# A ring of eight expert slots: given back slot by slot in place of pairs

## The chip, the core and the metric

The kernel runs on one core of a Trainium2 chip. A core has TensorE (matrix products and transposes into PSUM), VectorE, ScalarE, GpSimd and SyncE, each with an instruction queue of its own, and 16 DMA engines that move data between HBM and the on-chip memory SBUF. The engines agree through semaphores: an instruction adds to one when it ends, another waits until it has reached a constant. The metric is the device time of one launch in microseconds, taken as the median of several runs.

## The reference

One step of a decoder layer for a prompt of 1024 tokens and for eight single sample tokens: a mixer (retention and windowed attention) and then PEER, a product-key mixture of experts, which the change touches:

```python
def block(xb):                                   # 128 tokens
    qh = (xb @ w_pq).reshape(PEER_BLOCK, PEER_HEADS, 2, PEER_HALF)
    sc = jnp.einsum('thcq,hckq->thck', qh, sub_keys).astype(F32)
    ...
    top_s, top_pos = lax.top_k(cand, PEER_TOPK)  # 16 experts for each of 8 heads
    eidx = jnp.take_along_axis(cidx, top_pos, axis=-1)
    g = jax.nn.softmax(top_s, axis=-1)
    u = jnp.take(peer_u, eidx, axis=0)
    a = jax.nn.gelu(jnp.einsum('thkd,td->thk', u, xb).astype(F32), approximate=False)
    vsel = jnp.take(peer_v, eidx, axis=0)
    return jnp.einsum('thk,thkd->td', (g * a).astype(xb.dtype), vsel)
```

For each token and head 16 experts out of 16384 are picked; each has a row u and a row v of 1024 floats, which lie side by side in one table `uv` of 8 KB rows.

## The kernel before

Three parts run one after the other: the conditioning tables, the eight sample tokens, and then `layer`, which takes the prompt in T = 8 tiles of 128 tokens. The time after about 415 us belongs to `layer`.

In `layer`, the expert loop runs over N = 64 heads of tiles (`n`, eight heads for each tile), each with TOPK = 16 experts, which are taken in GROUPS = 8 groups of GRP = 2. For one expert of one head, every one of the 128 tokens needs another row of `uv`: one indirect DMA, issued by GpSimd (line 933), gathers 128 rows of 8 KB, 1 MB, into one slot of `ring`. The ring has RING = 8 slots, so expert `s` of a head lies in slot `s % 8`. What happens to a slot:

- VectorE (line 1638) waits until the slot has landed (`s_g[r]`), multiplies its u half with the tokens and sums: one dot product for each token. After both slots of a group it adds to `s_dot`.
- ScalarE waits for `s_dot`, applies gelu to both (line 1106), multiplies with the gates (1109), and scales the v half of both slots in place (1113); then it adds to `s_dg`.
- TensorE waits for `s_dg` and turns the v halves with eight 128 x 128 transposes for each slot (line 1348), which add up in the PSUM pair `psA` over all experts of a tile.
- After the 16 transposes of a group TensorE adds one to `s_free` (line 1352). GpSimd waits on `s_free` before the first gather of a group (line 944) and issues the second without a wait.

GpSimd does nothing else in the loop; before a head's first gather it waits also for the expert numbers (`s_top`, line 940). VectorE waits for the full count of `s_free` where it reads a finished tile out of `psA` (lines 1642 and 1670). After the loop the eight sample tokens' experts go through the same slots, one gather for each token's 128 rows (lines 950 to 953).

Between the groups each engine carries out pieces of the next tile's front end (projections, retention, attention, output projection, queries, expert choice). A `Pace` object on each engine runs those pieces whose due number is reached after a group (`pace.upto(n * GROUPS + q)`), so the order of instructions of each engine is fixed in the program, and a group stands behind the pieces that precede it. The weights of these pieces come through a ring of NB = 4 chunks of 512 KB that SyncE loads (lines 816 and 819) as soon as TensorE has used the chunk four before.

Of the kernel before, what the change touches and what calls it, by code (L numbers as in the profile page):

```python
# [37 lines left out]
TOPK = 16  # L38
NK = 128
SLOTS = HP * TOPK  # L40
RING = 8
GRP = 2
# [532 lines left out]
def layer(nc, a, sem, psA, psS, psT, psO, ident, tabs, subk, sc_s, early):  # L575

    GROUPS = TOPK // GRP
    STEPS = HP * GROUPS
    N = T * HP
# [10 lines left out]
    def own(t):  # L590
        return t not in SECOND
# [39 lines left out]
    with ExitStack() as ctx:  # L631
# [138 lines left out]
        s_free = sem("ring_free")  # L770
# [159 lines left out]
        @block.gpsimd  # L930
        def _(pool):
            def gather(r, index):
                pool.indirect_dma_start(ring[r][:], None, a["uv"],  # L933
                                        bass.IndirectOffsetOnAxis(ap=index, axis=0)).then_inc(s_g[r], 16)

            pool.memset(va, 1.0).then_inc(s_init, 1)
            pool.memset(state[:], 0.0).then_inc(s_init, 1)
            pool.memset(gretT[:], 1.0).then_inc(s_init, 1)
            for n in range(N):
                pool.wait_ge(s_top, n + 1)  # L940
                for s in range(TOPK):
                    j = n * GROUPS + s // GRP
                    if s % GRP == 0 and j >= RING // GRP:
                        pool.wait_ge(s_free, j - RING // GRP + 1)
                    gather(s % RING, expert[n % 2][:, s:s + 1])

            pool.wait_ge(s_xl, 32 * HP)
            pool.tensor_copy(expT[:], expT_f[:]).then_inc(s_sxT, 1)
            pool.wait_ge(s_sxT, 1)
            for b in range(B):  # L950
                if b % GRP == 0:
                    pool.wait_ge(s_free, N * GROUPS - RING // GRP + b // GRP + 1)
                gather(b, expT[:, b:b + 1])

        @block.scalar
# [174 lines left out]
        def _(pe):  # L1130
# [194 lines left out]
            def peer_scores(n):  # L1325
                pe.wait_ge(s_TA, 5 * (n // HP) + 5)
                if n >= 1:
                    pe.wait_ge(s_scc, n)
                pe.matmul(psO[0][:, 0:2 * NK], qT[:, n % HP, :], subk[:, n % HP, :],
                          start=True, stop=True).then_inc(s_sc, 1)  # L1330
# [5 lines left out]
            for n in range(N):  # L1336
                t, h = n // HP, n % HP
                for q in range(GROUPS):
                    if q == 0 and h == 0 and t >= 1:
                        pe.wait_ge(s_yT, t)  # L1340
                        for k in range(KT):
                            last = pe.transpose(psA[:, k * P:(k + 1) * P], yT[:, k, :], ident[:])
                        last.then_inc(s_yb, 1)
                        pe.wait_ge(s_out, t)
                    pe.wait_ge(s_dg, n * GROUPS + q + 1)
                    for s in range(q * GRP, q * GRP + GRP):
                        for k in range(KT):
                            last = pe.matmul(psA[:, k * P:(k + 1) * P],  # L1348
                                             ring[s % RING][:, D + k * P:D + (k + 1) * P], ident[:],
                                             start=(h == 0 and s == 0 and k % 4 == 0), stop=False, is_transpose=True,  # L1350
                                             skip_group_check=True)
                    last.then_inc(s_free, 1)
                    if q == 5 and n + AHEAD < N:
                        peer_scores(n + AHEAD)
                    pace.upto(n * GROUPS + q)

            pe.wait_ge(s_yT, T)
            for k in range(KT):
                last = pe.transpose(psA[:, k * P:(k + 1) * P], yT[:, k, :], ident[:])
            last.then_inc(s_yb, 1)  # L1360
            for b in range(B):
                pe.wait_ge(s_dgs, b + 1)
                for half in range(2):
                    last = pe.matmul(psS[0:B, half * 512:half * 512 + 512], coef[:, b, :],
                                     ring[b][:, D + half * 512:D + half * 512 + 512],
                                     start=(b == 0), stop=(b == B - 1), skip_group_check=True)
# [3 lines left out]
        def _(dve):  # L1370
            steps = [0]

            def step(ins):
                steps[0] += 1
                ins.then_inc(s_ch, 1)
                dve.wait_ge(s_ch, steps[0])

            def restart():
                dve.sem_clear(s_ch)
                steps[0] = 0  # L1380
# [223 lines left out]
            def choose_next(part, n):  # L1604
                u = n % 2
                if part == 1:
                    dve.wait_ge(s_scc, n + 1)
                choose(part, P, sc, delta[u], expert_f)
                if part == 2:
                    dve.sem_inc(s_scu, 1)  # L1610
                if part == 7:
                    dve.tensor_copy(expert[u][:], expert_f[:]).then_inc(s_top, 1)

            def gates(n):
                u = n % 2
                dve.wait_ge(s_ge, n + 1)
                step(dve.reciprocal(gsum[u][:, 1:2], gsum[u][:, 0:1]))
                dve.tensor_scalar(gate_h[u][:], gate_h[u][:], gsum[u][:, 1:2], None, ALU.mult).then_inc(s_gn, 1)
# [12 lines left out]
            for n in range(N):  # L1631
                t, h, u = n // HP, n % HP, n % 2
                restart()
                for q in range(GROUPS):
                    for s in range(q * GRP, q * GRP + GRP):
                        r = s % RING
                        dve.wait_ge(s_g[r], (n * (TOPK // RING) + s // RING) * 16 + 16)
                        last = dve.tensor_tensor_reduce(ring[r][:, 0:D], ring[r][:, 0:D], h2[t % 2][:], 1.0, 0.0,  # L1638
                                                        ALU.mult, ALU.add, dot[:, s:s + 1])
                    last.then_inc(s_dot, 1)  # L1640
                    if q == 0 and h == 0 and t >= 1:
                        dve.wait_ge(s_free, n * GROUPS)
                        if t + 1 < T and own(t + 1):
                            dve.wait_ge(s_T, 14 * (t + 1) + 1)
                            dve.wait_ge(s_owk, 16 * (t + 2))
                        else:
                            dve.wait_ge(s_oxm, 16 * (t + 1))
                        dve.tensor_tensor(yT, psA[:].rearrange("p (k i) -> p k i", k=KT),
                                          tabs[:, 5, :, B:B + 1].to_broadcast([P, KT, P]), ALU.mult).then_inc(s_yT, 1)
                    if n + 2 < N:  # L1650
                        choose_next(q, n + 2)
                    if q == 0 and h == 0 and t >= 1:
                        dve.wait_ge(s_xmid, 16 * t)
                        dve.wait_ge(s_yb, t)
                        dve.tensor_tensor(xmid[:], psA[:], xmid[:], ALU.add).then_inc(s_out, 1)
                    if q == 4 and n + 1 < N:
                        gates(n + 1)
                    if n == N - 2:
                        choose(q, ROWS_S, sc_s, delta_s, expert_s)
                        if q == GROUPS - 1:  # L1660
                            dve.sem_inc(s_tops, 1)
                            dve.sem_inc(s_gts, 1)
                    if n == N - 1 and q == 4:
                        dve.wait_ge(s_ges, 1)
                        step(dve.reciprocal(gsum_s[:, 1:2], gsum_s[:, 0:1]))
                        dve.tensor_scalar(gate_s[:], gate_s[:], gsum_s[:, 1:2], None, ALU.mult).then_inc(s_gts, 1)
                    pace.upto(n * GROUPS + q)

            restart()
            dve.wait_ge(s_free, N * GROUPS)  # L1670
            dve.tensor_tensor(yT, psA[:].rearrange("p (k i) -> p k i", k=KT),
                              tabs[:, 5, :, B:B + 1].to_broadcast([P, KT, P]), ALU.mult).then_inc(s_yT, 1)
            dve.wait_ge(s_xmid, 16 * T)
# [120 lines left out]
```

## Time and profile before

| | us |
|---|---|
| median of 3 runs | 3485.04 |
| lowest, highest | 3478.98, 3487.38 |
| the profiled execution | 3484.7 |
| its span, first to last instruction | 3482.9 |
| TensorE busy (matmul) | 2489.5 (71%) |
| VectorE busy | 2251.0 (65%) |
| ScalarE busy | 2041.1 (59%) |
| GpSimd busy | 1188.2 (34%) |

The profile is that of one execution; its own time is 1.8 us longer than the span. Busy time is an engine's share of the whole span; which engine or transfer holds up a stage is read from waits and from stretches of time. In the rows further down PE is TensorE's matmuls, DVE VectorE, ACT ScalarE, POOL GpSimd. "L1348" is line 1348 of the kernel. An indirect DMA's row on POOL is the time in which GpSimd makes its descriptors; the transfer itself follows.

### The profile page before, as it was taken

To read this page: it belongs to the slowest core of one execution; us is meant where nothing else is said; L and a number is where in the kernel's file an instruction comes from. 1 tells how busy PE (TensorE), PEld (TensorE's weight loads), DVE (VectorE), ACT (ScalarE), POOL (GpSimd) and SP (SyncE) were. 2 spreads that over 40 slices of the span, in tenths; PEclk is the share of its full clock that TensorE was granted. 3 is DMA by queue.
4 is the path that set the end of the run, shared out by engine and by line. 5 is a ranking of instruction groups with operands and counts; after the bars stand their busy time and mean duration, and the time that the engine had idled before them with its cause. 6 is when DMAs were issued, how large, how long until landed. Compare 5 with 4: busy or idle time off the path is not lost.

```text
span 3482.9 us, 35903 instructions
## 1 busy us (share of the span) xinstructions
PE 2489.5 (71%) x12243; PEld 1761.7 (51%) x12243; DVE 2251.0 (65%) x5362; ACT 2041.1 (59%) x3425; POOL 1188.2 (34%) x1054
## 2 busy tenths in 40 slices
PE   8878477778767677688776776787866776565555
PEld 2224245555554565555654664555654655555553
DVE  0132356666676876666877876666966877776774
ACT  0101147665595675665766865666856766665663
POOL 0000023334333343333333443433333434443443
PEclk9998688889988888899788888899888888766778
DMA  8746599999999999999999999999999999999997
GB/s 315 259 154 202 198 353 376 410 403 414 418 386 418 384 395 419 402 415 415 402 412 416 386 394 418 412 415 418 389 418 410 388 399 421 420 411 414 416 420 317
DMA packets 249207, 1326.03 MB, mean 381 GB/s; under 512 B 28352, under 2 KB 28848, under 8 KB 115648
## 3 DMA queue, kind: packets, MB, share of 16 engines
q0 software_dynamic: 149072, 1083.68, 76.1%
q1 hardware_dynamic: 99952, 240.05, 18.6%
q8 instruction: 97, 1.59, 0.2%
q14 instruction: 86, 0.70, 0.1%
HBM read 1309.55 MB, written 14.09 MB: 380 GB/s over the span
## 4 chain that ended last, share of the span: by engine, by line
DMA 36%; PE 21%; ACT 16%; DVE 14%; issue 4%; POOL 3%; POOLq 0%; DVEq 0%; PEldq 0%; ACTq 0%
DMA pr_ring<-uv,pr_expert 30%; PE pairA L1348 10%; ACT pr_ring L1113 8%; DVE pr_ring L1638 7%; PE pairS L1137 4%; POOL pr_ring L933 3%; PE pairS L1154 3%; ACT pr_act_h L1109 2%; DMA sb_w<-w_out 2%; DMA sb_w<-w_pq 2%; ACT L1106 1%; DMA sb_w<-w_in 1%; PE bank L1137 1%; ACT L1059 1%; ACT pr_act_h L1106 1%
## 5 line engine op out<-in xcount | busy, mean ns | idle before, releaser
L1348 PE MATMUL pairA<-sb_ident,pr_ring 128*128 128x128 f32 x8192 | 1289.9, 325 | 815.0 <-ACT pr_ring L1113 800.8
L933 POOL DMA_INDIRECT pr_ring<-uv,pr_expert x1024 | 1164.9, 1138 | 2007.4 <-PE pairA L1348 1679.3
L1638 DVE CUSTOM_DVE_ANT_0 pr_ring<-pr_ring,pr_h 128x1024 f32<-128x1024 f32 x1024 | 1242.1, 1224 | 698.2 <-DMA pr_ring<-uv,pr_expert 685.1
L1348 PEld LDWEIGHTS pairA<-sb_ident,pr_ring 128*128 128x128 f32 x8192 | 1161.8, 170 | 1018.1 <-ACT pr_ring L1113 958.7
L1113 ACT ACTIVATE pr_ring<-pr_ring,pr_act_h 128x1024 f32<-128x1024 f32 x1024 | 1120.2, 1141 | 16.7
L1106 ACT ACTIVATE pr_act_h<-pr_dot 128x2 f32<-128x2 f32 x512 | 104.0, 203 | 947.8 <-DVE pr_dot L1638 946.4
L1137 PE MATMUL pairS<-sb_w,pr_hT 128*128 128x512 f32 x560 | 273.3, 621 | 24.4 <-DMA sb_w<-w_in 17.0
L1109 ACT ACTIVATE pr_act_h<-pr_act_h,pr_gate_h 128x1 f32<-128x1 f32 x1024 | 245.8, 287 | 16.8
L1106 ACT ACT_TABLE_LOAD x130 | 166.8, 1283 | 11.5 <-DVE pr_dot L1638 9.3
L1137 PEld LDWEIGHTS pairS<-sb_w,pr_hT 128*128 128x128 f32 x560 | 104.6, 201 | 127.7 <-issue 100.6
L1137 PE MATMUL bank<-sb_w,pr_sp 128*128 128x512 f32 x336 | 157.9, 592 | 0.0
L1154 PE MATMUL pairS<-sb_w,pr_hT 128*128 128x512 f32 x256 | 124.4, 623 | 28.1 <-DMA sb_w<-w_pq 26.7
L1154 PE MATMUL pairS<-sb_w,pr_turned 128*128 128x512 f32 x256 | 126.0, 631 | 24.0 <-DMA sb_w<-w_out 21.3
L1137 PEld LDWEIGHTS bank<-sb_w,pr_sp 128*128 128x128 f32 x336 | 63.8, 190 | 80.5 <-issue 80.5
L1274 PE MATMUL pairS<-pr_kTva,pr_turned 64*128 64x512 f32 (+3 forms) x192 | 90.1, 581 | 10.6 <-DVE pr_st L1463 10.5
L164 PE MATMUL pairT<-ad_w,ad_cT 128*9 128x512 f32 x192 | 86.1, 603 | 10.0 <-DMA ad_w<-w_ada 10.0
L1154 PEld LDWEIGHTS pairS<-sb_w,pr_hT 128*128 128x128 f32 x256 | 48.0, 200 | 87.2 <-issue 43.7
L1154 PEld LDWEIGHTS pairS<-sb_w,pr_turned 128*128 128x128 f32 x256 | 48.9, 203 | 82.7 <-issue 44.7
L1638 DVE DVE_READ_ACCUMULATOR2_ANT pr_dot<- 128x1 f32 x1024 | 84.1, 82 | 0.0
L1092 ACT ACT_TABLE_LOAD x64 | 82.1, 1283 | 1.1
L1289 PEld LDWEIGHTS bank<-pr_kTva,pr_pt 128*128 128x128 f32 x504 | 76.8, 232 | 5.5 <-issue 2.8
L1289 PE MATMUL bank<-pr_kTva,pr_pt 128*128 128x65 f32 x504 | 77.6, 309 | 0.5 <-DVE pr_pt L1471 0.5
(308 smaller groups left out, 2105.3 us busy)
## 6 DMA issues: line engine op xcount, KB each, us to landing
sb_w<-w_in SPq DMA_DIRECT2D x140, 512.0 KB, 11.2
sb_w<-w_out SPq DMA_DIRECT2D x64, 512.0 KB, 9.9
sb_w<-w_pq SPq DMA_DIRECT2D x64, 512.0 KB, 11.5
ad_w<-w_ada SPq DMA_DIRECT2D x12, 2048.0 KB, 8.1
pr_ring<-uv,pr_expert POOLq DMA_INDIRECT x1024, 11.7
sb_wd<-w_in SPq DMA_DIRECT2D x7, 2048.0 KB, 9.2
pr_rows<-h SPq DMA_DIRECT2D x10, 512.0 KB, 7.3
de_kv<-k_sel SPq DMA_DIRECT2D x4, 1024.0 KB, 12.2
```

The lines of the kernel that those rows point to most:

```text
L164: last = pe.matmul(ps[c % 2][0:NC9, :], cT[:, k, :], w[c % WBUF][:, k, :], start=(k == 0), stop=(k == KT - 1))
L933: pool.indirect_dma_start(ring[r][:], None, a["uv"], bass.IndirectOffsetOnAxis(ap=index, axis=0)).then_inc(s_g[r], 16)
L1092: act.activation(gate_h[n % 2][:], delta[n % 2][:], ACT.Exp, accum_out=gsum[n % 2][:, 0:1]).then_inc(s_ge, 1)
L1106: act.activation(act_h[:, c], dot[:, c], ACT.Gelu).then_inc(s_gelu, 1)
L1109: last = act.activation(act_h[:, s:s + 1], act_h[:, s:s + 1], ACT.Identity, scale=gate_h[u][:, s:s + 1])
L1113: last = act.activation(ring[s % RING][:, D:2 * D], ring[s % RING][:, D:2 * D], ACT.Identity, scale=act_h[:, s:s + 1])
L1137: last = pe.matmul(out, lhs[:, k, :], w[i % NB][:, j, :], start=(k == 0), stop=(k == KT - 1))
L1154: last = pe.matmul(psS[:, j * 512:j * 512 + 512], lhs[:, k, :], w[i % NB][:, j, :], start=(k == 0), stop=(k == KT - 1))
L1274: last = pe.matmul(psS[:, c], aqT[e, h // 2, :], kT[e, h // 2, c], start=True, stop=True)
L1289: last = pe.matmul(out, pt[:, k * P:(k + 1) * P], va[:, k, h * VA:(h + 1) * VA], start=(k == 0), stop=(k == t))
L1348: last = pe.matmul(psA[:, k * P:(k + 1) * P], ring[s % RING][:, D + k * P:D + (k + 1) * P], ident[:], start=(h == 0 and s == 0 and k % 4 = ...
L1638: last = dve.tensor_tensor_reduce(ring[r][:, 0:D], ring[r][:, 0:D], h2[t % 2][:], 1.0, 0.0, ALU.mult, ALU.add, dot[:, s:s + 1])
```

## The change

TensorE adds one to `s_free` after the eight transposes of each slot, in place of one after the 16 of a group. GpSimd waits before each gather, from the ninth on, for the count that stands for the slot eight gathers earlier. The counts in VectorE's two waits and before the sample's gathers are in slots now. VectorE's and ScalarE's work stays in groups of two.

```diff
                 for s in range(TOPK):
-                    j = n * GROUPS + s // GRP
-                    if s % GRP == 0 and j >= RING // GRP:
-                        pool.wait_ge(s_free, j - RING // GRP + 1)
+                    if n * TOPK + s >= RING:
+                        pool.wait_ge(s_free, n * TOPK + s - RING + 1)
                     gather(s % RING, expert[n % 2][:, s:s + 1])
...
             for b in range(B):
-                if b % GRP == 0:
-                    pool.wait_ge(s_free, N * GROUPS - RING // GRP + b // GRP + 1)
+                pool.wait_ge(s_free, N * TOPK - RING + b + 1)
                 gather(b, expT[:, b:b + 1])
...
-                    last.then_inc(s_free, 1)
+                        last.then_inc(s_free, 1)
                     if q == 5 and n + AHEAD < N:
...
-                        dve.wait_ge(s_free, n * GROUPS)
+                        dve.wait_ge(s_free, n * TOPK)
...
-            dve.wait_ge(s_free, N * GROUPS)
+            dve.wait_ge(s_free, N * TOPK)
```

No instruction changes its place on any engine. On GpSimd, around the end of the first head and the start of the second, this stands in the program before (`ring_free` is `s_free`, `experts_chosen` is `s_top`, `pr_ring6` the ring's slot 6, `pr_expert0` the expert numbers of the even heads):

```order
L933 DMA pr_ring6<-uv,pr_expert0 128x2048 [waits ring_free]
L933 DMA pr_ring7<-uv,pr_expert0 128x2048
L933 DMA pr_ring0<-uv,pr_expert1 128x2048 [waits ring_free,experts_chosen]
L933 DMA pr_ring1<-uv,pr_expert1 128x2048
L933 DMA pr_ring2<-uv,pr_expert1 128x2048 [waits ring_free]
```

Every second gather goes out without a wait of its own. At the same place of GpSimd's program after the change:

```order
L933 DMA pr_ring6<-uv,pr_expert0 128x2048 [waits ring_free]
L933 DMA pr_ring7<-uv,pr_expert0 128x2048 [waits ring_free]
L933 DMA pr_ring0<-uv,pr_expert1 128x2048 [waits ring_free,experts_chosen]
L933 DMA pr_ring1<-uv,pr_expert1 128x2048 [waits ring_free]
L933 DMA pr_ring2<-uv,pr_expert1 128x2048 [waits ring_free]
```

Each gather has its wait on the ring; the order of the gathers is the same.

## Rows read from the trace of the kernel before

**Rows 1.** The page: TensorE's and others' busy time, DMA share in 40 slices

```profile
PE 2489.5 (71%) x12243; PEld 1761.7 (51%) x12243; DVE 2251.0 (65%) x5362; ACT 2041.1 (59%) x3425; POOL 1188.2 (34%) x1054
DMA  8746599999999999999999999999999999999997
```

**Rows 2.** Busy time by stretch: PE, PEld, DVE, ACT, POOL, clock, DMA share, GB/s

```profile
440.00:3440.00 3000.00, 2131.07 (x11234) 1630.77 (x11234) 2131.49 (x5095) 1976.34 (x3306) 1155.96 (x1016) 0.85 1.00 406
1250.00:1260.00 10.00, 7.34 (x45) 6.11 (x43) 6.66 (x15) 5.85 (x9) 3.62 (x4) 0.86 1.02 418
```

**Rows 3.** Line 933: idle time before it (us, times), time to landing

```profile
  PE pairA L1348: 1679.3, 467
...
DMA to landing us min/median/max: 5.4/11.7/22.9
```

**Rows 4.** Stretches with a DMA share under 0.95, columns as in rows 2

```profile
440.00:450.00 10.00, 5.04 (x33) 4.33 (x32) 9.40 (x29) 8.67 (x17) 3.82 (x5) 0.84 0.92 325
480.00:490.00 10.00, 9.92 (x30) 5.43 (x30) 0.00 (x0) 2.14 (x3) 1.88 (x2) 0.76 0.55 179
560.00:570.00 10.00, 4.30 (x18) 3.56 (x18) 8.96 (x22) 8.28 (x14) 1.22 (x2) 0.50 0.89 372
1000.00:1010.00 10.00, 7.84 (x55) 6.21 (x53) 9.58 (x23) 9.58 (x16) 6.26 (x5) 0.99 0.88 315
1200.00:1220.00 20.00, 11.40 (x50) 9.45 (x51) 19.13 (x51) 18.91 (x29) 4.48 (x5) 0.71 0.82 313
1430.00:1440.00 10.00, 6.35 (x37) 5.96 (x38) 9.00 (x21) 8.90 (x21) 3.74 (x3) 0.66 0.86 332
1960.00:1990.00 30.00, 22.88 (x134) 20.11 (x135) 27.02 (x70) 29.44 (x43) 9.91 (x10) 0.78 0.85 322
2030.00:2050.00 20.00, 16.55 (x105) 16.03 (x106) 18.77 (x42) 17.30 (x26) 8.88 (x8) 0.74 0.90 344
2520.00:2530.00 10.00, 8.39 (x74) 7.87 (x73) 8.23 (x17) 6.86 (x12) 6.32 (x6) 1.00 0.87 324
2730.00:2740.00 10.00, 9.38 (x54) 7.46 (x53) 8.77 (x22) 9.81 (x14) 3.30 (x3) 0.79 0.69 258
2800.00:2810.00 10.00, 7.95 (x69) 7.43 (x68) 9.16 (x18) 7.83 (x13) 6.09 (x5) 1.00 0.80 290
```

**Rows 5.** Timeline at 1203 us: start, us, engine, line; in brackets idle before

```profile
1203.67 3.68 PE L1348 MATMUL pairA<-sb_ident,pr_ring 128*128 128x128 f32 x16 [4.13 <-ACT pr_ring L1113]
...
1207.62 1.36 POOL L933 DMA_INDIRECT pr_ring<-uv,pr_expert  x1 [7.32 <-PE pairA L1348]
...
1209.29 0.94 POOL L933 DMA_INDIRECT pr_ring<-uv,pr_expert  x1 [0.30 <-issue]
```

**Rows 6.** Timeline at 1512 us, the same

```profile
1512.81 1.96 PE L1348 MATMUL pairA<-sb_ident,pr_ring 128*128 128x128 f32 x16 [0.50 <-ACT pr_ring L1113]
...
1515.05 0.94 POOL L933 DMA_INDIRECT pr_ring<-uv,pr_expert  x1 [3.22 <-PE pairA L1348]
```

**Rows 7.** The page: chain of work by line, and two costliest groups of instructions

```profile
DMA pr_ring<-uv,pr_expert 30%; PE pairA L1348 10%; ACT pr_ring L1113 8%; DVE pr_ring L1638 7%; PE pairS L1137 4%; POOL pr_ring L933 3%; PE pairS L1154 3%; ACT pr_act_h L1109 2%; DMA sb_w<-w_out 2%; DMA sb_w<-w_pq 2%; ACT L1106 1%; DMA sb_w<-w_in 1%; PE bank L1137 1%; ACT L1059 1%; ACT pr_act_h L1106 1%
L1348 PE MATMUL pairA<-sb_ident,pr_ring 128*128 128x128 f32 x8192 | 1289.9, 325 | 815.0 <-ACT pr_ring L1113 800.8
L933 POOL DMA_INDIRECT pr_ring<-uv,pr_expert x1024 | 1164.9, 1138 | 2007.4 <-PE pairA L1348 1679.3
```

**Rows 8.** The chain of work from 440 to 560 us: start, us, what

```profile
465.32 14.48 DMA sb_w<-w_in
...
543.08 3.68 PE pairA L1348 x32
```

**Rows 9.** Who waited for whom, 440 to 3440 us: total us, times, longest

```profile
PE pairS L1154 <- DMA sb_w<-w_pq: 26.7, 16, 2.6
PE pairS L1154 <- DMA sb_w<-w_out: 21.3, 15, 3.0
...
PE pairS L1137 <- DMA sb_w<-w_in: 17.0, 8, 3.4
```

## The prediction

> **What bounds the kernel now.** I read the page first, for shares and slices, then stretches of 3000 us and of 10 us, then the waits of GpSimd, then two short timelines, and last the waits for weight chunks. On the page no engine is busy more than 71% of the span, while the DMA line stands at 9 in every slice from the sixth to the last but one [rows 1]. The stretch from 440 to 3440 us, which is the expert loop with the next tile's front end woven into it, has a DMA share of 1.00 and 406 GB/s; a quiet stretch of 10 us inside it moves 418 GB/s [rows 2]. So the loop is bound by the bytes that the 16 DMA engines move, and most of those are the 1024 gathers of the ring. Nothing in TensorE, VectorE, ScalarE or GpSimd shortens the time by itself; only DMA engines that stand idle are time to be had.
>
> Second, who asks for those bytes. GpSimd waits 1679.3 us in 467 waits for TensorE to free a group, so in 467 of the 508 group waits (512 groups less the first four, which find the ring empty) the gather goes out as soon as its slots come free [rows 3]. The ring is always full; what varies is how much of it sits in the DMA queue. A gather takes 11.7 us in the median from issue to landing, and 5.4 us at the least [rows 3]: there is normally a stock of queued gathers in front of the DMA engines. An earlier issue into a queue that has a stock moves no byte earlier.
>
> Third, where the stock runs out. I cut 440 to 3440 us into 300 stretches of 10 us. In 55 the DMA share is below 1.00, together 40.5 us short of full; in 23 it is below 0.95, together 32.5 us short. Shown are the first, the last and nine between, those that touch as one stretch [rows 4]. In 21 of the 23 VectorE or ScalarE is busy for over 8.7 of the 10 us: pieces of the next tile's front end have been woven in and hold up the groups, the queued gathers drain, and the DMA engines wait for the next release.
>
> **What each part costs.** *The release by slot.* TensorE turns a group's two slots with 16 transposes in a row. In the slow form at 1203.67 us a group took 3.68 us and GpSimd's next gather began at 1207.62, 0.27 us after the group's end (1203.67 + 3.68 = 1207.35), having waited 7.32 us for it; the second gather followed after 0.94 to 1.36 us of work and 0.30 us of issue [rows 5]. In the fast form at 1512.81 the group took 1.96 us and the gather began 0.28 us after its end [rows 6]. All 8192 transposes are 1289.9 us busy [rows 7], which is 2.52 us for a group of 16. With the change the first slot is released after 8 of the 16, so its gather begins half a group earlier: 0.98 us in the fast form, 1.84 in the slow one, 1.26 us in the mean. The second slot comes free when the whole group did before. Its gather waits for that or for its predecessor (0.94 + 0.30 = 1.24 us), whichever is later, so it begins between 0.98 and 1.24 us earlier than before in these two forms. Both gathers of a pair therefore move by about half a group.
>
> *The waits on GpSimd.* There are 508 more waits for the ring in the loop and 4 more before the sample's gathers. Queued behind a waiting gather are only the gathers behind it, in the order they had; nobody else's work is on this engine in the loop. GpSimd works 1164.9 us on the 1024 gathers [rows 7] out of some 3000, so its own time is covered; were that cover gone, 508 waits at the 0.27 us that a release takes to arrive would be 137 us. In the loop the second slot's wait is normally over when the first gather has been issued, or costs the release's own way of 0.27 us, which ran before too. I put it at nothing, and the bounds at 0 and, on the 23 short stretches alone, 23 x 0.27 = 6 us.
>
> *The increments on TensorE.* 512 more increments, one in the middle of each group. The trace has no group with one in its middle, but it has two groups run back to back, with the increment of the first between them: 32 transposes in 3.68 us, 1.84 for each 16, against 1.96 for a group alone [rows 6, 8]. So an increment inside a row of transposes shows no price, and I take nothing. The other bound is that it breaks the row as the end of a group does: 1.96 - 1.84 = 0.12 us, 512 x 0.12 = 61 us of TensorE, of which the 10% count that the chain of work spends on these transposes [rows 7]: 6 us. The Trainium skill (TensorE: Matmul & The Clock Gate, section "The cost: per-tile semaphore tail") speaks against the change: each increment is said to add 26.3 ns, and one on the last tile to be enough, since matmuls finish in order. By it 512 increments would be an estimated 13.5 us of TensorE, and the sum below would be 3478 in place of 3465 if all of that were on the path; the back-to-back groups don't show it.
>
> *VectorE's two waits* for the whole ring (before the tile's sum is read) count slots in place of groups and end at the same transpose: nothing. *The sample's gathers* at the end wait for their expert numbers, not for the ring, and go out one behind the other: nothing.
>
> **The sum.** What can be saved is a short stretch's own shortfall, and no more than one earlier start in each: while one hold-up lasts, the pieces behind it start earlier too, so the head start counts once. Stretches that touch belong to one hold-up (1200 with 1210; 1960 to 1990; 2030 with 2040), which leaves 19. Eleven of them are short by 1.26 us or less and give all they have: 0.8 + 1.1 + 1.0 + 1.0 + 0.6 + 0.8 + 1.2 + 0.9 + 1.0 + 1.1 + 0.6 = 10.1 us. Eight are short by more and give one half group: 8 x 1.26 = 10.1 us. Together 20.2 us. The profiled execution took 3484.7 us, 1.8 more than its span of 3482.9 and 0.3 below the median of the three runs, so no shift is needed: 3484.7 - 20.2 = **3465 us**, 0.6% less. What is late next at these places is ScalarE and VectorE, which stay as loaded as they are.
>
> The bounds: at most all 40.5 us that any stretch is short, and 2 us more for shortfalls that the mean share hides, 3442. At least nothing, which is the case below.
>
> **Rivals.** *The hold-up simply moves.* In the short stretches ScalarE and VectorE are the full engines [rows 4]; if what ends the hold-up is their work and not the data, an earlier landing finds them busy, the ring stands full a little longer at the other end, and the DMA rows go idle one group later for the same time. Against it: when the hold-up is over the loop runs at the DMA's pace again, and bytes moved during it need not be moved after it. For it: several hold-ups span more than one turn of the ring (1960 to 1990 is 30 us). With a quarter of the sum left: 3480. Chance 0.27.
>
> *Waits and increments cost what their bounds say.* Then 6 us on GpSimd and 6 on TensorE come off the 20: 3477. For it speaks that no row shows an increment in mid-group; against it the 32 transposes in 3.68 us. Chance 0.05.
>
> *Gathers crowd out the weights* (the slower one). Weight chunks share the DMA engines with the gathers. TensorE waits 26.7 us in 16 waits for w_pq, 21.3 in 15 for w_out, 17.0 in 8 for w_in [rows 9], and on the chain of work 14.48 us of waiting for a w_in chunk stand ahead of the worst stretch, 480 to 490, where the share fell to 0.55 [rows 4, 8]. If gathers that go out 1.26 us sooner hold each of these 39 chunks back by as much, TensorE loses 39 x 1.26 = 49 us, and the groups queued behind on TensorE with it: 3484.7 - 20 + 49 = 3514. It decides once more than 20 of those 49 us (41%) become idle DMA time instead of time in which DMA moves gathers. The Trainium skill (DMA: Bandwidth & Descriptors, section "Queues, rings and completion order") says that each DMA engine takes turns between queues packet by packet, so that a longer gather queue takes no larger share of the turns; that speaks against this rival, and no row here shows the turns. From the rows alone: while TensorE waits for a chunk the DMA engines are moving that chunk or a gather, and 1.00 over the whole loop leaves little that could be lost. Chance 0.10.
>
> *The change doesn't do what it says:* not so; the order of GpSimd's gathers is as before and each from the ninth on has its own wait. No chance is given to it.
>
> **How the numbers follow.** Forecast 3465 (gain of 10.5 us or more): 0.58. Hold-up moves 0.27 and the bounds' costs 0.05, both within 10.5 us: 0.32. Crowding 0.10. A measurement of this kernel can tell about 0.3%, 10.5 us, from no change. The range runs from 3442, the bound of all idle time, to 3488, where the two cases of no change lie, with the upper end of the runs before (3487.4); outside are the crowding and some 5% below. Faster 0.58, same 0.32, slower 0.10.
>
> **What the profile after would show.** Right: GpSimd's waits for TensorE come some 1020 times and are shorter, with a first gather that begins in the middle of a group; the sum short of full over the 300 stretches falls from 40.5 to about 20 us, the rate over the loop rises from 406 to about 409 GB/s, and 1200 to 1220 and 2730 to 2740 show higher shares. If the hold-up moves, the gathers start earlier but the sum of shortfalls stays near 40. If weights are crowded out, TensorE's waits for w_pq, w_out and w_in rise from 65 us towards 110, and new stretches below 0.95 stand beside them. The forecast is wrong altogether if DMA is not what paces the loop: then the share would fall at an unchanged time, or the time would move without it.

## The result and the profile after

The changed kernel takes 3467.53 us in the median of five runs (3464.01 to 3471.95), the kernel before 3485.04 (five runs). The ratio is 0.9946 with a 95% interval of 0.9932 to 0.9961: 17.5 us, 0.5% less. The profiled execution of the change is the slowest of its five, 3471.95 us, with a span of 3470.1 us, 12.8 us under the span before. One run of the kernel before (4110 us) and one of a version with four ring slots (6946 us) lie far outside all other runs of their kernels and are left out of every time given here.

First the release itself, at the place of [rows 5], which is reached 1.4 us earlier now. The timeline of the changed kernel (start, us, engine, line; in brackets the idle time before and what ended it; TensorE's transposes are line 1346 now):

```profile
1202.27 3.67 PE L1346 MATMUL pairA<-sb_ident,pr_ring 128*128 128x128 f32 x16 [3.94 <-ACT pr_ring L1111]
...
1204.51 1.93 POOL L933 DMA_INDIRECT pr_ring<-uv,pr_expert  x1 [5.61 <-PE pairA L1346]
...
1206.75 0.94 POOL L933 DMA_INDIRECT pr_ring<-uv,pr_expert  x1 [0.30 <-issue]
```

The group of 16 transposes begins at 1202.27 and ends 3.67 us later, at 1205.94. The first gather starts at 1204.51, in the middle of it, where before it started 0.27 us behind its end. That is 1204.51 - 1202.27 = 2.24 us after the group's start in place of 1207.62 - 1203.67 = 3.95: 1.71 us of head start, close to the 1.84 that half of a slow group was put at. The second gather is 0.30 us behind the first, as before, and starts 4.48 us after the group's start in place of 5.62.

Who waits for that, from the list of GpSimd's idle time before line 933 (us in total, times), and the time from issue to landing:

```profile
  PE pairA L1346: 1701.5, 642
...
  issue: 128.7, 388
...
DMA to landing us min/median/max: 5.5/12.5/23.2
```

Against [rows 3] GpSimd still waits some 1700 us, in 642 pieces in place of 467: the ring is as full as it was. What changed is where a slot spends its time. A gather now takes 12.5 us in the median to land, 0.8 more than before. The DMA engines didn't get slower (the rates are below); the queue in front of them holds more.

And where the 12.8 us went. Stretches of the kernel before (columns as in [rows 2]), the second tile's projections and the rest of the loop:

```profile
440.00:620.00 180.00, 131.21 (x627) 87.77 (x626) 109.10 (x279) 113.15 (x183) 52.96 (x50) 0.87 0.95 364
620.00:3420.00 2800.00, 1987.82 (x10541) 1532.06 (x10542) 2012.22 (x4799) 1848.73 (x3100) 1095.30 (x961) 0.85 1.00 408
```

The second stretch ends at 3420 us because the changed kernel issues its last gather of the loop at 3419.8 us. The same two of the changed kernel, and the places of [rows 4] at 1200 and 1960 us:

```profile
440.00:620.00 180.00, 132.39 (x593) 87.75 (x594) 104.55 (x262) 106.41 (x173) 45.73 (x45) 0.85 0.93 355
620.00:3420.00 2800.00, 2003.53 (x10612) 1548.73 (x10611) 2025.79 (x4823) 1865.15 (x3124) 1120.34 (x970) 0.84 1.01 411
...
1200.00:1220.00 20.00, 13.15 (x69) 11.13 (x70) 18.81 (x51) 19.61 (x27) 6.80 (x6) 0.66 0.91 352
...
1960.00:1990.00 30.00, 26.61 (x154) 22.26 (x155) 27.39 (x66) 29.42 (x43) 13.97 (x12) 0.80 0.91 351
```

The rate over the 2800 us rises from 408 to 411 GB/s; 2800 x (1 - 408 / 411) = 20 us. That says how much, not where. Cut into stretches of 10 us, the 278 from 620 to 3400 us fall into two kinds. Those that move 400 GB/s or more have a mean of 418 GB/s in the kernel before and in the change alike, so the deeper queue doesn't make full DMA engines faster. The others number 44 before, in 21 places, and lack bytes worth 64 us at 418 GB/s; in the change they number 35 and lack 49 us. The 15 us between are the gain, less what the first 180 us lost, and they lie in these places. The stretch from 1200 goes from 313 to 352 GB/s, that from 1960 from 322 to 351. VectorE and ScalarE are as busy there as before (18.81 and 19.61 of 20 us, 19.13 and 18.91 before): the hold-ups are still there, with fewer bytes missing in them. The first 180 us fell from 364 to 355 GB/s, a loss that the experiments take up below.

### The profile page after: what moved, and what is told of

Read it like the earlier page. It is cut to its first block, busy times and chain, and to the rows that moved or that the text cites. A ratio compares the mean times of both kernels' runs of the same rounds, so it can differ in the third digit from the quotient of the medians.

```text
span 3470.1 us, 35903 instructions
## 1 busy us (share of the span) xinstructions
PE 2497.6 (72%) x12243; PEld 1770.6 (51%) x12243; DVE 2254.4 (65%) x5362; ACT 2040.8 (59%) x3425; POOL 1200.9 (35%) x1054
## 4 chain that ended last, share of the span: by engine, by line
DMA 36%; PE 21%; ACT 16%; DVE 14%; issue 4%; POOL 3%; POOLq 0%; DVEq 0%; PEldq 0%; ACTq 0%
DMA pr_ring<-uv,pr_expert 30%; PE pairA L1346 9%; ACT pr_ring L1111 8%; DVE pr_ring L1636 7%; PE pairS L1152 4%; PE pairS L1135 4%; POOL pr_ring L933 3%; DMA sb_w<-w_out 2%; ACT pr_act_h L1107 2%; DMA sb_w<-w_pq 2%; ACT L1104 2%; DMA sb_w<-w_in 1%; PE bank L1135 1%; ACT L1057 1%; PE bank L1287 1%
## 5 line engine op out<-in xcount | busy, mean ns | idle before, releaser
L933 POOL DMA_INDIRECT pr_ring<-uv,pr_expert x1024 | 1177.0, 1149 | 1982.0 <-PE pairA L1346 1701.5
L1346 PE MATMUL pairA<-sb_ident,pr_ring 128*128 128x128 f32 x8192 | 1291.0, 325 | 785.9 <-ACT pr_ring L1111 771.2
L1135 PE MATMUL pairS<-sb_w,pr_hT 128*128 128x512 f32 x560 | 277.4, 629 | 27.5 <-DMA sb_w<-w_in 20.4
L1104 ACT ACT_TABLE_LOAD x130 | 166.8, 1283 | 11.7 <-DVE pr_dot L1636 9.5
L1152 PE MATMUL pairS<-sb_w,pr_turned 128*128 128x512 f32 x256 | 127.6, 637 | 27.3 <-DMA sb_w<-w_out 24.6
L1152 PE MATMUL pairS<-sb_w,pr_hT 128*128 128x512 f32 x256 | 123.1, 618 | 29.1 <-DMA sb_w<-w_pq 27.7
## 6 DMA issues: line engine op xcount, KB each, us to landing
pr_ring<-uv,pr_expert POOLq DMA_INDIRECT x1024, 12.5
```

The source lines that it names most:

```text
L933: pool.indirect_dma_start(ring[r][:], None, a["uv"], bass.IndirectOffsetOnAxis(ap=index, axis=0)).then_inc(s_g[r], 16)
L1104: act.activation(act_h[:, c], dot[:, c], ACT.Gelu).then_inc(s_gelu, 1)
L1135: last = pe.matmul(out, lhs[:, k, :], w[i % NB][:, j, :], start=(k == 0), stop=(k == KT - 1))
L1152: last = pe.matmul(psS[:, j * 512:j * 512 + 512], lhs[:, k, :], w[i % NB][:, j, :], start=(k == 0), stop=(k == KT - 1))
L1346: last = pe.matmul(psA[:, k * P:(k + 1) * P], ring[s % RING][:, D + k * P:D + (k + 1) * P], ident[:], start=(h == 0 and s == 0 and k % 4 = ...
```

## Experiments

The question is whether the early start of the gathers, and that alone, is the gain, and why it is 17 us and not 10 or 500. The theory: the loop runs at the DMA engines' pace; a stock of queued gathers covers everything outside the hold-ups, and in each hold-up the DMA engines wait shorter by the head start. Rivals: the added waits or increments matter by themselves; the hold-up only moves; early gathers crowd out the weights.

### The two halves of the change alone

TensorE counts slots, GpSimd waits for pairs (against the change):

```diff
-                    if n * TOPK + s >= RING:
-                        pool.wait_ge(s_free, n * TOPK + s - RING + 1)
+                    if s % GRP == 0 and n * TOPK + s >= RING:
+                        pool.wait_ge(s_free, n * TOPK + s - RING + GRP)
```

> TensorE counts each slot after its eight transposes, as in the change, but GpSimd waits once for each pair of slots, for the count of the second, as in the kernel before. No gather can start earlier than before; only the 512 added increments are there. Theory (the gain is the earlier start of gathers while DMA engines stand idle): the time of before, 3485 us, within 5 us. Rival (the increments have a price, hidden under the gain of the change): up to 6 us slower, 3491. Rival (the gain has nothing to do with early gathers): 3468, as the change.

Measured: 3483.14 us, ratio to before 0.9994 (0.9979 to 1.0008).

TensorE counts groups as before, GpSimd waits before each gather (against the kernel before):

```diff
-                    if s % GRP == 0 and j >= RING // GRP:
+                    if j >= RING // GRP:
                         pool.wait_ge(s_free, j - RING // GRP + 1)
```

> GpSimd waits before each gather, as in the change, but TensorE counts groups of two, so the second wait of a pair is always over already. Theory: the time of before, 3485 us, within 5 us; the 508 added waits lie beside the DMA engines' work. Rival (a wait costs the 0.27 us that a release takes to arrive, in the short stretches): up to 6 us slower, 3491. Rival (smoother issue by waits is itself the gain): 3468.

Measured: 3487.80 us, ratio 1.0006 (0.9992 to 1.0020).

Neither half does anything by itself, gain or price. Both intervals leave out the change's ratio. GpSimd's waits for the ring are the 467 of before again, 470 and 483 of them, and from 620 to 3420 us the rate is the 408 GB/s of before. So the gain needs both, the early release and a gather that uses it. Of the bounds that were kept for the price, the 6 us of the increments lie outside the first interval, which ends 3 us above the kernel before; the 6 us of the waits lie just inside the second, which ends 7 us above it.

### One more head start

ScalarE gives each scaled slot to TensorE by itself, on top of the change:

```diff
-                        last = act.activation(ring[s % RING][:, D:2 * D], ring[s % RING][:, D:2 * D], ACT.Identity,
-                                              scale=act_h[:, s:s + 1])
-                    last.then_inc(s_dg, 1)
+                        act.activation(ring[s % RING][:, D:2 * D], ring[s % RING][:, D:2 * D], ACT.Identity,
+                                       scale=act_h[:, s:s + 1]).then_inc(s_dg, 1)
...
-                    pe.wait_ge(s_dg, n * GROUPS + q + 1)
                     for s in range(q * GRP, q * GRP + GRP):
+                        pe.wait_ge(s_dg, n * TOPK + s + 1)
```

> The change, and the step before it made finer in the same way: ScalarE gives each scaled slot to TensorE by itself, so TensorE's eight transposes of the first slot run beside the scaling of the second, and both slots come free about 1.1 us earlier (one scaling of 1.1 us). The same computation. Theory (each hold-up gives back one more head start, as far as idle DMA time is left): the change gave 17 us for 1.26 us of head start, so 1.1 us more give about 10 to 15, 3453 to 3458. Rival (what is left of idle DMA time belongs to ScalarE's and VectorE's own work and moves along): 3467, no change to the change. Rival (512 more waits and increments on TensorE and ScalarE cost): above 3470.

Measured: 3458.80 us, ratio 0.9920 (0.9901 to 0.9939): 0.26% under the change, about 9 us, just short of the 10 to 15 expected. Its stretch from 620 to 3420 us, and the time from issue to landing:

```profile
620.00:3420.00 2800.00, 2031.05 (x10644) 1543.20 (x10645) 2030.26 (x4832) 1869.22 (x3133) 1090.55 (x969) 0.84 1.01 412
```

```profile
DMA to landing us min/median/max: 5.5/13.6/23.9
```

The stock grew again (11.7, 12.5, 13.6 us to landing) and the rate with it (408, 411, 412 GB/s), by less each time. The bytes that the slow stretches from 620 to 3400 us lack are worth 38 us now, after 64 before and 49 in the change. The two intervals, of this version and of the change, overlap; that it is faster than the change rests on a second pair of runs as well (0.9919 against 0.9947, below).

### The other direction

GpSimd waits once for four slots (against the change):

```diff
-                    if n * TOPK + s >= RING:
-                        pool.wait_ge(s_free, n * TOPK + s - RING + 1)
+                    if s % 4 == 0 and n * TOPK + s >= RING:
+                        pool.wait_ge(s_free, n * TOPK + s - RING + 4)
```

> The other direction: TensorE counts slots as in the change, but GpSimd waits once for four slots. The first pair of each four starts one group later than in the kernel before, 5.9 us in the mean of the loop (3000 us for 508 groups). Theory (the stock of queued gathers covers it outside the hold-ups, and each of 19 hold-ups loses up to 5.9 us): 3485 + 19 x 5.9 = 3597 at most, if no new hold-ups arise, and clearly above 3500; the sum of DMA shortfalls grows by what the time grows. Rival (the loop doesn't care when gathers start, DMA being full): 3485.

Measured: 3740.97 us, ratio 1.0738 (1.0713 to 1.0763): 254 us lost, over twice what was called the most. Two groups and the next four gathers from the timeline of this kernel, then its landing times and its loop:

```profile
1503.04 3.68 PE L1347 MATMUL pairA<-sb_ident,pr_ring 128*128 128x128 f32 x16 [4.47 <-ACT pr_ring L1112]
...
1507.36 2.07 PE L1347 MATMUL pairA<-sb_ident,pr_ring 128*128 128x128 f32 x16
...
1507.49 0.94 POOL L933 DMA_INDIRECT pr_ring<-uv,pr_expert  x1 [10.51 <-PE pairA L1347]
1508.73 0.94 POOL L933 DMA_INDIRECT pr_ring<-uv,pr_expert  x1 [0.30 <-issue]
1509.98 0.94 POOL L933 DMA_INDIRECT pr_ring<-uv,pr_expert  x1 [0.30 <-issue]
1511.22 0.93 POOL L933 DMA_INDIRECT pr_ring<-uv,pr_expert  x1 [0.30 <-issue]
```

```profile
DMA to landing us min/median/max: 5.3/9.5/21.6
```

```profile
620.00:3680.00 3060.00, 2097.79 (x10604) 1630.79 (x10603) 2026.29 (x4822) 1862.95 (x3120) 1078.37 (x969) 0.81 0.95 376
```

The first of the four waits 10.51 us and the other three follow at 1.24 us each. The stock is smaller (9.5 us to landing), and now it runs dry in far more places than 19: of 324 stretches of 10 us from 440 us on, 98 have a DMA share under 0.95, against 23 before. The condition of the expectation, "if no new hold-ups arise", is what failed. The rate tells the size: with 376 GB/s in place of 408, 3060 us are 3060 x (1 - 376 / 408) = 240 us longer than need be. So the curve is steep on the side of a smaller stock and flat on the other.

### Without a stock

The loop with four ring slots in place of eight, given back in pairs (the first diff, against the kernel before) and by slot (the second, against the change); the other uses of `RING` in the loop become 4 alike, and the sample's gathers keep their eight slots:

```diff
-                    if s % GRP == 0 and j >= RING // GRP:
-                        pool.wait_ge(s_free, j - RING // GRP + 1)
-                    gather(s % RING, expert[n % 2][:, s:s + 1])
+                    if s % GRP == 0 and j >= 4 // GRP:
+                        pool.wait_ge(s_free, j - 4 // GRP + 1)
+                    gather(s % 4, expert[n % 2][:, s:s + 1])
```

> The kernel before with four ring slots in the loop in place of eight (the sample's eight gathers at the end keep eight), given back in pairs. The stock of queued gathers is gone: with two pairs in flight a pair's round is at least 5.4 us to landing, 2.5 for the second slot, 1.2 of VectorE, 2.9 of ScalarE, 2 to 3.7 of TensorE, 0.3 and 0.9 of GpSimd, about 15.5 us, so 7.8 us for a pair in place of 5.9. Theory: about 3485 + 512 x 1.9 = 4460, more with the front end's hold-ups, and a DMA share well below 0.9 in the loop. Rival (the loop is bound by bytes however the ring is cut): 3485.

```diff
-                    if n * TOPK + s >= RING:
-                        pool.wait_ge(s_free, n * TOPK + s - RING + 1)
-                    gather(s % RING, expert[n % 2][:, s:s + 1])
+                    if n * TOPK + s >= 4:
+                        pool.wait_ge(s_free, n * TOPK + s - 4 + 1)
+                    gather(s % 4, expert[n % 2][:, s:s + 1])
```

> The change with four ring slots in the loop, to be set against the pairs with four slots. Theory (without a stock every turn of the ring counts, not 19 hold-ups): 256 turns x 1.26 us of head start = about 320 us less than the pairs with four slots, at least 200. Rival (the head start is worth a fixed few us by smoother issue, stock or not): 10 to 30 us less.

Measured: 5000.16 us in pairs (ratio 1.4361, 1.4320 to 1.4402) and 4665.77 by slot, the median of three runs (1.3379, 1.3332 to 1.3426). The difference is 334 us, where 256 turns x 1.26 us had given 320. That the two lie so close is in part luck: a transpose takes 380 and 370 ns in the mean of these two kernels, in place of the 325 behind the 1.26, so half a group is 1.5 to 1.6 us there and 256 of them would be 390 to 404 us. The transposes of the pairs, and of the slots:

```profile
L1348 PE MATMUL pairA<-sb_ident,pr_ring 128*128 128x128 f32 x8192 | 1616.2, 380 | 1980.1 <-ACT pr_ring L1113 1969.0
L1346 PE MATMUL pairA<-sb_ident,pr_ring 128*128 128x128 f32 x8192 | 1559.3, 370 | 1712.5 <-ACT pr_ring L1111 1701.1
```

The loop of the pairs, and that of the slots:

```profile
620.00:4900.00 4280.00, 2373.56 (x10628) 1863.44 (x10627) 2044.93 (x4850) 1872.82 (x3129) 1029.69 (x970) 0.71 0.72 269
```

```profile
620.00:4600.00 3980.00, 2332.87 (x10682) 1830.51 (x10681) 2052.33 (x4866) 1882.92 (x3146) 1077.82 (x975) 0.73 0.79 291
```

The same edit on the same loop is worth 334 us when the DMA engines are 72% busy and 17 us when they read 1.00. That settles what the edit buys: a shorter turn of the ring, on every turn where no stock covers it. The level of the pairs was missed: 4460 expected, "more with the hold-ups", and 5000 measured; the 15.5 us round had left out the pieces of the front end between the groups. That these are the missing 540 us was not tested.

### Do early gathers crowd out the weights?

The first trace of the change lost time in one place, 440 to 620 us, where TensorE waits for chunks of w_in. With pairs for the first four heads (against the change):

```diff
-                    if n * TOPK + s >= RING:
+                    if n < 4 and s % GRP == 0 and n * TOPK + s >= RING:
+                        pool.wait_ge(s_free, n * TOPK + s - RING + GRP)
+                    if n >= 4:
                         pool.wait_ge(s_free, n * TOPK + s - RING + 1)
```

> The change, but for the first four heads (the gathers up to some 650 us, while the second tile's projections wait for weight chunks) GpSimd waits in pairs as before. In the profile of the change this stretch was the one place that lost: the 64th gather landed 3.6 us later than before. Theory A (gathers that start early hold back the weight chunks there): that loss goes, the 64th gather lands at 652 to 658 us, and the whole is some 4 us faster than the change, 3463. Theory B (the loss was one execution's scatter): 3467, the change's time, and the 64th gather anywhere between 652 and 660.

Measured: 3468.76 us, ratio 0.9947 (0.9929 to 0.9964). The same with the slots that ScalarE gives singly:

> Slots given by ScalarE to TensorE singly (3459 us, ratio 0.992), with GpSimd waiting in pairs in the first four heads. Theory A: some 4 us less than that, 3455, and the 64th gather lands at 652 to 658 us. Theory B: 3459. It is also the fastest version in sight.

Measured: 3456.42 us, ratio 0.9919 (0.9898 to 0.9940), the lowest median of all, and not to be told from 0.9920 without the pairs. In neither did the loss go away: the gather that the expectations call the 64th (number 64, counted from 0) landed at 658.3 and 659.2 us, against 660.1 in the change and 656.5 before, and the two stretches from 440 to 620 us read 361 GB/s each. For the time that is theory B; both landings lie just above theory A's 652 to 658 us. Among all traces of this loop with pairs in the first heads that gather landed at 652.0 to 659.2 us, among those with single slots at 653.5 to 660.1. The spread among kernels that don't differ there says the same: 364 before, 372 with increments only and 363 with waits only; 355 in the first trace of the change and 367 in the second, next. One execution's first 180 us scatter by some 4 us, and no loss by crowding can be made out in them.

### The change once more, and nothing in pairs

> The changed kernel once more, on the chip of the run beside it, for a second trace of it. Theory: ratio 0.994 to 0.996, near 3468 us; the sum short of full over the 10 us stretches is again below the 40.5 us of before, near 33, and the rate over the loop above 406 GB/s. Rival (what the first trace showed was scatter from one execution to the next): a sum of 37 to 41, as in the two runs that moved only increments or only waits.

Measured: 3470.57 us, ratio 0.9951 (0.9932 to 0.9970). The span of its trace is 3465.1 us, and the loop reads:

```profile
440.00:620.00 180.00, 134.43 (x625) 90.08 (x623) 109.10 (x275) 111.27 (x181) 49.99 (x48) 0.85 0.96 367
620.00:3420.00 2800.00, 1991.75 (x10618) 1533.35 (x10619) 2026.26 (x4827) 1866.22 (x3127) 1110.05 (x969) 0.85 1.01 411
```

411 GB/s from 620 us on, as in the first trace and in the change with pairs for the first four heads; the three kernels without early gathers all have 408. The sum short of full over the 298 stretches of 10 us from 440 to 3420 us is 26.0 us here and 33.3 in the first trace, against 40.5 before, 36.8 with increments only and 39.0 with waits only. The missing bytes from 620 to 3400 us part the kernels more clearly: 44 us here and 49 in the first trace, against 64, 67 and 66; the stretches of 400 GB/s or more have 418 GB/s in all five traces.

Last, VectorE and ScalarE slot by slot too, on top of ScalarE's single release (against the change; the lines of TensorE are those of that version):

```diff
-                    act.wait_ge(s_dot, j + 1)
-                    c = slice(q * GRP, q * GRP + GRP)
-                    act.activation(act_h[:, c], dot[:, c], ACT.Gelu).then_inc(s_gelu, 1)
...
+                    for s in range(q * GRP, q * GRP + GRP):
+                        i = n * TOPK + s + 1
+                        act.wait_ge(s_dot, i)
+                        act.activation(act_h[:, s:s + 1], dot[:, s:s + 1], ACT.Gelu).then_inc(s_gelu, 1)
...
-                    last.then_inc(s_dot, 1)
+                                                 ALU.mult, ALU.add, dot[:, s:s + 1]).then_inc(s_dot, 1)
```

> On top of the slots that ScalarE gives singly to TensorE (3459 us, ratio 0.992): VectorE counts each dot product and ScalarE does gelu, gate and scaling for one slot after the other, so nothing in the loop is done in pairs any more. The same computation. For a slot the way from its dot product to the end of its scaling is 0.2 + 0.24 + 1.1 = 1.5 us in place of 2.9 for the pair, so both slots come free about 1 us earlier again; ScalarE does 512 more gelus of 0.2 us and, standing in order, waits between the two slots while pieces of the front end stand behind it. Theory (head starts add up while DMA engines stand idle): 5 to 8 us less, 3451 to 3454. Rival (ScalarE is the full engine of the hold-ups, and its longer work and its waits lengthen them): no gain or slower, 3459 to 3480.

Measured: 3460.22 us, ratio 0.9927 (0.9911 to 0.9942): no gain over 0.9920, as the rival had it. Its gathers take longer to land than in any other version, 15.0 us in the median, and its slow stretches lack 38 us, as without this edit: a longer queue by itself is no gain. The two lines of ScalarE that the edit touches most, first of the version before this edit, then of this one (columns: xcount, busy us, mean ns, idle before):

```profile
L1104 ACT ACTIVATE pr_act_h<-pr_dot 128x2 f32<-128x2 f32 x512 | 103.9, 203 | 924.9 <-DVE pr_dot L1635 923.6
```

```profile
L1105 ACT ACTIVATE pr_act_h<-pr_dot 128x1 f32<-128x1 f32 x1024 | 203.1, 198 | 705.5 <-DVE pr_dot L1634 700.9
```

A gelu of one column takes as long as one of two, so the line doubles, and ScalarE is busy 2161.80 us from 440 to 3420 us in place of 1977.74. That ScalarE's added work in the hold-ups eats the shorter way is argued from this row; the runs show only that the gain is not there.

## Why the prediction was right

The forecast was 3465 us with 3442 to 3488; measured were 3467.5, and 3470.6 when it was measured again. By its own steps:

**The bound.** That the loop is bound by bytes, and only what the DMA engines lose in the hold-ups can be had, is shown from both sides: the same edit gives 334 us with the DMA engines at 72% and 17 at 1.00, and outside the slow stretches the kernel before, the two halves and the change all run at 418 GB/s.

**The head start.** Half a group was right: 1.71 us at the place of [rows 5], 1.84 forecast. Counted from the group's start, its two gathers landed 1.42 and 1.58 us earlier than before. With no stock in the way 334 us over 256 turns are 1.31 us a turn, less than the 1.5 to 1.6 of half a group in those two loops.

**The free edits.** Waits and increments cost nothing that can be made out (0.9994 and 1.0006), as taken. The Trainium skill's rule on increments (TensorE: Matmul & The Clock Gate, section "The cost: per-tile semaphore tail") would have put an estimated 13.5 us on TensorE; the run with the increments alone shows none of it in the time (3483.1 against 3486.4 us beside it). TensorE isn't the late engine here (it waits 800.8 us for ScalarE before these transposes), so the time says little on the price of one increment. A group in the slow form took 3.68 us before and takes 3.67 with an increment in its middle; TensorE's busy time on all transposes, 1289.9 us before and 1291.0 and 1281.1 in the two traces of the change, scatters too much to show 13.5.

**The sum.** 20.2 us forecast, 17.5 measured, and 17.8 between the spans of the second trace and of the kernel before (3465.1 and 3482.9). The size came out, but its account did not: the sum short of full was to fall by the gain, from 40.5 to about 20 us, and fell to 33.3 and 26.0, by 7 and 14.5 of the 12.8 and 17.8 us that those two executions saved. (That is up to 3420 us; the last two of the 300 stretches lie behind the change's last gather.) The step that was wrong is to take the DMA share as the full measure of what can be had. A stretch of the kernel before that the sum counts at nothing (columns as in [rows 2]):

```profile
2470.00:2480.00 10.00, 7.92 (x60) 6.66 (x61) 9.62 (x25) 9.36 (x13) 5.72 (x5) 1.00 1.00 386
```

The share is 1.00 and 32 GB/s are missing to 418. Of the 44 slow stretches from 620 us on 21 have a share of 0.97 or more; together the 44 lack 64 us by bytes and 31 by share, where the prediction had given 2 us to what the share hides. The packets themselves show why: a gather's packets have the same mean size in the slow stretches and in the others (7281 and 7282 bytes), and each takes 304 ns in the mean in the slow ones and 281 in the others. So a DMA engine counts as busy there and moves less. Weight chunks aren't the reason; they are 5% of the bytes in the slow stretches and 13% in the others. What makes these packets longer wasn't tried.

By bytes the account closes: 15 and 21 us fewer are missing from 620 us on, in the first and the second trace. The rule of one head start at most for each hold-up gives 25 us with the 21 hold-ups that bytes show there, and 16 with the 15 that the share shows (20.2 less 4.2 for the four before 620 us). So the rule has the right size, and that 20.2 came within 3 us of the time is in part luck.

**The rivals.** That the hold-up only moves is out as a whole: the missing bytes fell by about as much as the time, and further head start gave further gain. That it moves in part would fit the shrinking steps (17, then 9, then nothing) and is not settled. Crowding was out: TensorE's waits for the three kinds of chunks are 27.7 + 24.6 + 20.4 = 73 us, in place of the 65 of [rows 9] and far from 110, and 66 us in the second trace; the loss in the one stretch that lost lies within the scatter.

**What was to be seen.** "Some 1020 waits" of GpSimd on TensorE contradicted the text itself, which had the second slot's wait over by the time the first gather is issued; measured are 642. The rate was forecast at 409 GB/s from 440 us on; up to 3420 us the two traces have 407 and 409, with 406 before.

## What to carry to other kernels

A ring in front of a full engine is worth its stock, not its turn: first look whether the engine that paces the loop ever runs dry, and where; giving slots back earlier pays there, here by 0.7 to 1.0 us for each of 21 hold-ups, somewhat less than a head start, and nothing elsewhere. Look for these places by the rate in GB/s against that of quiet stretches; the busy share of the DMA engines showed half of what was missing. The same edit pays on every turn once the ring is too small to hold a stock, so ring size and release belong in one thought: eight slots in fours lost 254 us, eight in pairs to eight singly gained 17, and four singly instead of in pairs 334. A finer step upstream can stop paying; here that was gelu by slot, which added instructions to an engine that is full in the hold-ups.

## What had not been expected

A gather's work on GpSimd is not constant: 0.94 us at most places, but 1.93 us for the first gather of the hold-up at 1204.51, and again at the same place of the program in the second trace. The row of VectorE beside it is a dot product (`pr_ring`, line 1636 now):

```profile
1204.41 1.22 DVE L1636 CUSTOM_DVE_ANT_0 pr_ring<-pr_ring,pr_h 128x1024 f32<-128x1024 f32 x1
```

The gather starts 0.10 us into it and ends at 1206.44. The last 0.94 us of that begin at 1205.50, when the dot product is about over. It is so nearly everywhere: of the gathers whose work took over 1.5 us, 177 of 178 before and 186 of 188 in the change start while a dot product runs, and those that start outside one take 0.94 us in the median. As the traces read, the work waits for the dot product to end and then takes its usual time; no run without the dot products was made. The second gather, which is free to go at 1205.94 with the group's end, and could start 0.27 us later, at 1206.21, waits for GpSimd until 1206.75. Its head start is 1.14 us in this way (4.48 in place of 5.62) where 1.68 was to be had.

A timing of the kernel before lies up to 0.6% from its median (3465 to 3492 us among the 15 runs beside the versions with four slots, median 3485), so a gain of 0.5% needs the five or more runs on each side that the intervals above rest on, and one pair of traces (12.8 us here, 17.8 there) doesn't measure it.
